# Differential attention: order at the entrance, gains on transposed heads, no idle matmuls between heads

**Trace summary.** One profiled execution on the slowest core, in us unless ns is written; L12 is line 12 of the kernel. 1 busy time (PEld: TensorE's weight loads), 2 busy tenths in 40 slices (PEclk: granted clock), 3 DMA queues, 4 the chain that ended last, 5 costly groups with the idle time before them and its releaser, 6 DMA issues.

```text
span 1443.9 us, 18459 instructions
## 1 busy us (share of the span) xinstructions
PE 1411.2 (98%) x6655; PEld 1161.3 (80%) x6655; DVE 1151.6 (80%) x1030; ACT 945.3 (65%) x831; POOL 65.8 (5%) x92
## 2 busy tenths in 40 slices
PE   7999999999989999999999999999999999999997
PEld 6867888887867788888888888888888888888885
DVE  5566455567696799898888888888888888888996
ACT  5654534344465677777777777777777777777775
POOL 0400100000031000000000000000000000001000
PEclk9999999999999999999999999999999999999999
DMA  9603655555426689999999999999999999999993
GB/s 337 234 1 117 234 174 182 196 178 172 146 89 234 247 304 361 363 382 384 365 387 384 366 371 407 362 363 404 372 365 388 382 374 374 398 353 387 422 385 118
DMA packets 127005, 435.39 MB, mean 302 GB/s; under 512 B 9040, under 2 KB 13552, under 8 KB 112624
## 3 DMA queue, kind: packets, MB, share of 16 engines
q1 hardware_dynamic: 119504, 419.33, 77.6%
q0 software_dynamic: 3200, 11.54, 2.0%
q10 hardware_dynamic: 4256, 3.92, 0.9%
HBM read 426.89 MB, written 7.87 MB: 301 GB/s over the span
## 4 chain that ended last, share of the span: by engine, by line
PE 84%; issue 8%; DVE 4%; ACT 2%; DMA 1%; POOL 0%; POOLq 0%; SPq 0%; DVEq 0%; ACTq 0%
PE ps L1675 77%; PE ps L2129 2%; PE ps L1689 1%; DVE wlo L1549 1%; DVE wlo L1010 1%; PE ps L1854 1%; DMA raw<-w_in_even 1%; ACT whi L505 1%; PE ps L1705 1%; DMA outputs<-y_f 1%; PE ps L1818 0%; PE ps L1846 0%; PE ps L2136 0%; POOL share L988 0%; DVE mx L1147 0%
## 5 line engine op out<-in xcount | busy, mean ns | idle before, releaser
L1549 DVE TENSOR_TENSOR wlo<-raw,whi 128x2048 fp32r<-128x2048 f32 x330 | 750.6, 2290 | 102.9 <-ACT whi L785 102.1
L785 ACT ACTIVATE whi<-raw 128x2048 fp32r<-128x2048 f32 x330 | 630.2, 1917 | 203.4 <-PE ps L1675 196.5
L1675 PE MATMUL ps<-whi,xghi 128*128 128x512 f32 x896 | 354.9, 396 | 2.9 <-DVE wlo L1549 2.9
L1675 PE MATMUL ps<-whi,xglo 128*128 128x512 f32 x896 | 350.0, 391 | 0.0
L1675 PE MATMUL ps<-wlo,xghi 128*128 128x512 f32 x896 | 349.6, 390 | 0.0
L1675 PEld LDWEIGHTS ps<-whi,xghi 128*128 128x128 f32 x896 | 168.6, 188 | 42.7 <-DVE wlo L1549 9.4
L1675 PEld LDWEIGHTS ps<-whi,xglo 128*128 128x128 f32 x896 | 168.5, 188 | 36.2
L1675 PEld LDWEIGHTS ps<-wlo,xghi 128*128 128x128 f32 x896 | 168.8, 188 | 33.4
L1675 PE MATMUL ps<-whi,hehi 128*128 128x512 f32 x448 | 176.2, 393 | 0.1
L1675 PE MATMUL ps<-whi,helo 128*128 128x512 f32 x448 | 174.5, 389 | 0.0
L1675 PE MATMUL ps<-wlo,hehi 128*128 128x512 f32 x448 | 174.4, 389 | 0.0
(11 more groups left out here) (299 smaller groups left out, 1145.0 us busy)
## 6 DMA issues: line engine op xcount, KB each, us to landing
raw<-w_gu_moe SPq DMA_DIRECT2D x221, 1024.0 KB, 7.1
raw<-w_down_moe SPq DMA_DIRECT2D x112, 1024.0 KB, 7.1
raw<-w_gu_dense SPq DMA_DIRECT2D x22, 1024.0 KB, 5.0
raw<-w_in_odd SPq DMA_DIRECT2D x12, 1024.0 KB, 5.0
raw<-w_down_dense SPq DMA_DIRECT2D x11, 1024.0 KB, 5.0
raw<-w_in_even SPq DMA_DIRECT2D x6, 1024.0 KB, 14.3
raw<-w_out_even SPq DMA_DIRECT2D x4, 1024.0 KB, 7.4
raw<-w_out_odd SPq DMA_DIRECT2D x4, 1024.0 KB, 5.4
```

Of the source, the lines that this page charges most:

```text
L785: nc.scalar.activation(whi[n % SPLIT][:, :], src[:, :], ACT.Copy).then_inc(s_hi, 1)
L1549: dve.tensor_tensor(wlo[n % SPLIT][:, :], src[:, :], whi[n % SPLIT][:, :].bitcast(F), ALU.subtract).then_inc(s_lo, 1)
L1675: last = pe.matmul(out, left[l], right[r], start=start and i == 0, stop=stop and i == 2)
```

**Starting point.**

- median of 3 runs: 1443.77 us (1442.35 to 1445.72)
- the profiled execution: time, span: 1445.71 us, 1443.9 us
- granted TensorE clock, mean: 0.996
- TensorE matmul busy: 1411.2 us (98%)
- VectorE busy: 1151.6 us (80%)
- ScalarE busy: 945.3 us (65%)
- DMA: 435.39 MB, mean 302 GB/s
- chain that ended last: PE 84%, issue 8%, DVE 4%, ACT 2%

**Task.**

```python
def block(start, q1b, q2b):                  # 8 heads of 128 values, two maps of 64 each
    mask = chunk_causal_mask(start, s)
    p1 = masked_softmax(jnp.einsum('bhqd,bhkd->bhqk', q1b, k1) * scale, mask)
    p2 = masked_softmax(jnp.einsum('bhqd,bhkd->bhqk', q2b, k2) * scale, mask)
    a = p1 - lam * p2
    return jnp.einsum('bhqk,bhkd->bhqd', a.astype(v.dtype), v)
o = sweep_query_blocks(block, (q1, q2))
return rms_norm(o, subln_g) * (1.0 - lambda_init)
...
h = h + from_heads(out_c) @ w_out_odd[i]
h = h + moe_swiglu(rms_norm(h, ffn_norm_g[layer]), w_router[i], w_gu_moe[i], w_down_moe[i])
```

**Change tried.** ScalarE splits tile `T_IN1 + 11` and takes the first head's exponentials ahead of its wait for the first half of the values; VectorE takes the first two heads' maxima and the first difference ahead of the split of tile `T_OUT1`. TensorE deals its value blocks out otherwise (3, 2, 1, then 3, 3, 4 in the first three heads, where it was 4, 4, then 3, 3, 2). The idle matmuls between the heads go (four ahead of the first head, two in each from the fourth on). The maxima of two maps are one instruction for each row tile. The head norm's gain is no longer multiplied on GpSimd along the free axis, but as a per-partition scale when the transposed heads are split; it comes in transposed with the other norm gains.

```diff
-        V1_PIECES = (3, 3, 2)
+        V1_PIECES = (3, 3, 4)
@@ ScalarE
+            upto(T_IN1 + 11)
+            exponentials(UNITS0)
             act.wait_ge(s_used, T_IN1 + 10)
             act.wait_ge(s_rstd, RSTD[MIX1])
             for t in range(TT):
                 copy_out(("in1", 4, t), vC[:, t, 0:CH], scale=scale_of(MIX1, t))
             upto(T_OUT1)
-            exponentials(UNITS0)
...
-                    nc.scalar.activation(xhi[:, i - 3, :], headT_bank(i - 3), ACT.Copy).then_inc(c_hi, 1)
+                    nc.scalar.activation(xhi[:, i - 3, :], headT_bank(i - 3), ACT.Copy, scale=sub_gain[:, 0:1]).then_inc(c_hi, 1)
@@ GpSimd
-                for t in range(TT):
-                    head = xn[:, t, hd * C_DV:(hd + 1) * C_DV]
-                    col = SUBLN + C_HEADS * t + hd
-                    step(pool.tensor_scalar(head, head, rstd[:, col:col + 1], None, ALU.mult))
-                settle()
                 heads = xn[:, :, hd * C_DV:(hd + 1) * C_DV]
-                pool.tensor_tensor(heads, heads, spread(g_sub, [P, TT, C_DV], 1), ALU.mult).then_inc(s_sub, 1)
+                roots = rstd[:, SUBLN + hd:SUBLN + hd + C_HEADS + 1:C_HEADS]
+                pool.tensor_tensor(heads, heads, spread(roots, [P, TT, C_DV], 2), ALU.mult).then_inc(s_sub, 1)
@@ VectorE
+            dve.tensor_scalar(sub_gain[:, 0:1], ps[:, 0, 4 * KB:4 * KB + 1], 1.0 - LAMBDA_INIT, None, ALU.mult)
             dve.tensor_copy(gT[:], ps[:, 0, 0:4 * KB]).then_inc(s_gT, 1)
...
-                for m in range(maps if u >= A_HEADS else 0):
-                    for t, (c0, c1) in enumerate(((0, 128), (128, 384))):
-                        col = 2 * m + t
-                        step(dve.reduce_max(mx[:, u, col:col + 1], ps[:, 2 * (u % 2) + m, c0:c1], AX.X))
+                b = 2 * (u % 2)
+                for t, (c0, c1) in enumerate(((0, 128), (128, 384)) if u >= A_HEADS else ()):
+                    if maps == 1:
+                        step(dve.reduce_max(mx[:, u, t:t + 1], ps[:, b, c0:c1], AX.X))
+                    else:
+                        step(dve.reduce_max(mx[:, u, t:t + 3:2], ps[:, b:b + 2, c0:c1], AX.X))
...
             maxima(UNITS0)
-            upto(T_OUT1)
             maxima(UNITS0 + 1)
             difference(UNITS0)
             for i in range(C_HEADS + 1):
...
-                if i == 1:
-                    upto(T_OUT1 + 1)
+                if i < 2:
+                    upto(T_OUT1 + i)
...
-                        dve.tensor_tensor(xlo[:, i - 3, :], headT_bank(i - 3), xhi[:, i - 3, :].bitcast(F),
-                                          ALU.subtract).then_inc(c_lo, 1)
+                        dve.scalar_tensor_tensor(xlo[:, i - 3, :], headT_bank(i - 3), sub_gain[:, 0:1],
+                                                 xhi[:, i - 3, :].bitcast(F), ALU.mult, ALU.subtract).then_inc(c_lo, 1)
...
-                    last = dve.scalar_tensor_tensor(head, head, rstd[:, col:col + 1], g_sub, ALU.mult, ALU.mult)
+                    last = dve.tensor_scalar(head, head, rstd[:, col:col + 1], None, ALU.mult)
@@ TensorE
-            v1_pieces(4)
+            v1_pieces(3)
             all_read(before_units1, (2, 3))
             scores(UNITS0 + 1)
-            v1_pieces(4)
+            v1_pieces(2)
             for u in range(UNITS0, UNITS):
                 i = u - UNITS0
                 if u + 2 < UNITS:
                     scores(u + 2)
-                if i >= 3 or i == 0:
-                    if i:
-                        pe.wait_ge(s_pT, u)
-                    keep_warm(2 if i else 4, PT_BANK)
+                if i == 0:
+                    v1_pieces(1)
                 if i:
                     pe.wait_ge(s_pT, u)
                 pe.wait_ge(s_diff, i + 1)
```

More of the change, by code:

```diff
@@ L102, in build @@
         wr = sb("wr", [P, KB, N_EXP])
-        to_512 = sb("to_512", [P, 32])
+        sub_gain = sb("sub_gain", [P, 32])
         raw = [sb(f"raw{i}", [P, 2048]) for i in range(RAW)]
@@ L107, in build @@
         h = sb("h", [P, TT, D])
-        gain_rows = sb("gain_rows", [4 * KB, P])
+        gain_rows = sb("gain_rows", [4 * KB + 1, P])
         gT = sb("gT", [P, 4 * KB])
@@ L148, in build @@
         fold = consts[0:2 * N_EXP, C_FOLD:C_FOLD + 8]
-        g_sub = small_g[:, B_QL + B_KVL:]
         with ExitStack() as reuse:
@@ L493, in _ @@
                           a["kv_norm_b"][0:1, :].to_broadcast([P, B_KVL])).then_inc(s_small, 16)
-            act.dma_start(g_sub, a["subln_g"][0:1, :].to_broadcast([P, C_DV])).then_inc(s_small, 16)
+            act.dma_start(gain_rows[4 * KB:4 * KB + 1, :], a["subln_g"][0:1, :]).then_inc(s_rows, 16)
             with nc.allow_non_contiguous_dma(reason="256 positions, the router's short rows"):
@@ L742, in _ @@
                 act.wait_ge(c_t, hd - (C_HEADS - 3) + 1)
-                nc.scalar.activation(xhi[:, hd, :], headT_bank(hd), ACT.Copy).then_inc(c_hi, 1)
+                nc.scalar.activation(xhi[:, hd, :], headT_bank(hd), ACT.Copy, scale=sub_gain[:, 0:1]).then_inc(c_hi, 1)
             upto(T_OUT1 + 3)
@@ L1101, in _ @@
             dve.wait_ge(s_rstd, 2)
-            dve.wait_ge(s_small, 48)
+            dve.wait_ge(s_small, 32)
             for t in range(TT):
@@ L1113, in _ @@
             dve.tensor_tensor(llo[:, 2, :], bank("lat1")[:, 0:S], lhi[:, 2, :].bitcast(F), ALU.subtract).then_inc(s_loT, 1)
-            step(dve.tensor_scalar(g_sub, g_sub, 1.0 - LAMBDA_INIT, None, ALU.mult))
             dve.wait_ge(s_lam_in, 64)
@@ L1348, in _ @@
                 dve.wait_ge(c_hi, hd + 1)
-                dve.tensor_tensor(xlo[:, hd, :], headT_bank(hd), xhi[:, hd, :].bitcast(F), ALU.subtract).then_inc(c_lo, 1)
+                dve.scalar_tensor_tensor(xlo[:, hd, :], headT_bank(hd), sub_gain[:, 0:1], xhi[:, hd, :].bitcast(F),
+                                         ALU.mult, ALU.subtract).then_inc(c_lo, 1)
                 if hd == C_HEADS - 3:
@@ L1739, in _ @@
             pe.wait_ge(s_consts, 16)
-            pe.wait_ge(s_rows, 32)
-            pe.transpose(ps[:, 0, 0:4 * KB], gain_rows[:, :], ident[0:4 * KB, 0:4 * KB]).then_inc(s_gfull, 1)
+            pe.wait_ge(s_rows, 48)
+            pe.transpose(ps[:, 0, 0:4 * KB + 1], gain_rows[:, :], ident[0:4 * KB + 1, 0:4 * KB + 1]).then_inc(s_gfull, 1)
             pe.wait_ge(s_x, 16 * TT)
```

**Predicted.** The prediction took the order of work across the engines to set the end, with TensorE busy to the end; savings of 3.6 + 0.4 + 1.0 = 5 us gave 1439.0 us, range 1436.2 to 1441.6.

**Outcome.** New time over old: 0.9982, so close to no change.

The changed kernel takes 1441.12 us (median of 12 runs, 1439.62 to 1442.39) where the kernel before takes 1443.66 us (12 runs): a ratio of 0.9982, 95% interval 0.9975 to 0.999, so 2.5 us faster.

A forecast was written before the change was run, and what follows sets the result against it.

The forecast's parts named there:

- GpSimd's fewer steps and the first loads are off the chain: Whole program, with the loads at its start: GpSimd's fewer steps and the first loads do not affect the time; no figure.
- The entrance: Second layer's first scores: early split and exponentials bring the first transposes 4.5 us earlier, of which 3.6 us stays.
- the moved subtraction: VectorE's 2.29 us weight subtraction, now inside the first head's step: leaves 2.4 us there, 3.6 us with closed gaps.
- The idle pairs: Two idle matmuls per head, 0.52 us on the chain: without them, from the fifth head on, perhaps 1 us in all.
- The maxima: Later heads: merged maxima, 1.06 us for four before, save perhaps 0.13 us in each head.
- the low parts: Later heads: the fused low parts take back about half of what the merged maxima save.
- The strongest way to slower: Heads without idle matmuls: TensorE's clock falls, some 10 us of work takes twice as long, 1449 us; slower: chance 0.06.
- 3.6 + 0.4 + 1.0 = 5 us: Second layer's attention: 3.6 us from the entrance, 0.4 from the maxima net of low parts, 1.0 from the idle pairs.
- 4.65 us: Entrance: the figure from which the 2.29 us subtraction was taken to leave 2.4 us in the first head's step.

**Why the prediction was right in its direction and too large in its size.**

**The main cause.** The change wins about 5.3 us in the second layer's attention and loses about 2 us at the start of the program, where a new load holds the first transpose. From the end of the first 96 products to the last block of the output projection (the two marks of what follows) the trace has 407.77 us before and 402.49 after. With the gain loaded as a column behind the other loads, so that the first transpose no longer waits for it, the kernel took 1438.44 us, 5.3 under before; the kernel before with only the row's load took 1445.35 us, 1.6 over before; the whole change took 1441.12.

**The step that failed: "GpSimd's fewer steps and the first loads are off the chain".** For the first loads this was wrong, and the prediction gave no figure for them. In the trace of before the weight tile's load, which lands at 10.82 us, set the start, and ScalarE waited 0.71 us for it. But the gain's row is the last of the small loads that the first transpose waits for, and all that follows hangs on this transpose: it moved from 7.07 to 9.90 us, past what slack there was, and the first products went from 14.51 to 16.52 us. The row has 0.5 KB and took 6.27 us from issue to landing, behind two broadcast loads of its own queue and beside megabytes of weights. The Trainium skill, "DMA: Bandwidth & Descriptors", section "Anatomy of one DMA — SWDGE (gpsimd) path", has a fixed cost of about 2.0 us for a transfer through GpSimd's path and a share by size; taken for this load on ScalarE's queue, as an estimate, it would land near 5.5 us and cost nothing. The trace has 9.77 us, and the measurement decides. For GpSimd the step does not hold by the traces either: VectorE's difference of the two maps, which is on the chain, took 1.22 us beside GpSimd's multiply by the gain and 0.75 us without it.

**The entrance was right in mechanism and undersized.** The prediction had the first transposes 4.5 us earlier and 3.6 us left after the moved subtraction. The trace has 399.59 against 404.00 us, with a start that was 0.49 us later, so 4.9 us; and with the whole change the fourth head's transposes were still 4.41 us earlier (413.33 against 417.74). With this order alone (the value blocks dealt anew, no idle matmuls ahead of the first head) some of it was given back, but less than forecast: counted from the end of the first products, the first head's transposes were 4.76 us earlier, the third's 4.80, and the fourth's, behind their idle pair, 4.13, as is the last block. The kernel was 3.9 us faster. The prediction took VectorE to limit there, by its 9.65 busy of 10 us; that figure is of 420 to 430 us. Where the 2.29 us subtraction went, from 400 to 410 us, VectorE was busy for 8.45 us before and 9.72 after: its gaps took in more than half of it.

**The idle pairs were oversized.** They were expected to give about 1 us. With them put back into the changed kernel it took 1441.15 us instead of 1441.12; the trace shows 0.41 us. A pair on the chain was read as a saving of much of its length, but other engines stood right behind it: without the pairs TensorE waits 0.63 and 0.48 us for VectorE's difference ahead of the last two heads' transposes.

**The maxima, the gain and GpSimd gave 0.7 us, partly by another way than forecast.** The prediction had 0.4 us, from maxima 0.13 us shorter in each head and half of it given back in the low parts. Between the marks are 403.64 us with the new entrance alone and 402.90 with everything but the removed idle pairs, 0.74 less. The maxima did shorten by 0.13 us. The larger movements lie beside GpSimd's multiplies: the difference went from 1.22 to 0.75 us in each of the last five heads, where GpSimd no longer multiplies by the gain beside it, and the scaling of the maxima went from 0.20 to some 0.54 us in each of the last four, where GpSimd's remaining multiply now falls. Where GpSimd is idle, in the first three heads, both kernels have 0.75 and 0.17 us. No run changed GpSimd's work alone, so this is read from the traces and not shown by a trial.

**The tail gave back 0.5 us.** From the last head's transposes to the last block of the output projection are 9.84 us before and 10.36 after, with or without the idle pairs, and 9.83 with the entrance alone. The chains show where: 0.29 us by the next block of products, ahead of which VectorE now stands idle for 0.27 us until ScalarE's high part is done, and some 0.08 us in each of two high parts and one low part, which the gain makes longer (0.47 against 0.38 us on ScalarE, 0.48 against 0.42 on VectorE).

**The strongest way to slower did not come.** Without the idle matmuls the granted clock stayed at 1.00 through the heads. The one trace in which it fell there had them all: the kernel before with only the row's load shows a mean of 0.83 from 400 to 410 us, after TensorE had waited 1.74 us for exponentials. In the kernel before the clock fell at the start: a mean of 0.83 from 10 to 20 us, which lengthened its first 96 products from 20.25 to 21.77 us. The Trainium skill, "TensorE: Matmul & The Clock Gate", section "What's actually happening", has the number of slow first matmuls vary from run to run of one kernel. The traces here are one each of several kernels: the products were slow at first after TensorE had stood idle for 2.06 us (before) and 2.08 us (the entrance alone), and not after 1.32 us (the gain as a column), though they began early in all three. Whether the run or the longer wait made the difference is not shown. So the pair of traces hides some 1.5 us of the loss at the start. It shows 5.0 us where the medians show 2.5; what makes up the other 1.0 us was not found.

**The sum.** Predicted: 3.6 + 0.4 + 1.0 = 5 us. By the traces between the marks: 4.1 for the entrance, 0.7 for the maxima, the gain and GpSimd together, 0.4 for the idle pairs, 5.3 in all (rounded terms); less 1.6 to 2.7 at the start by the timed runs. That leaves 2.6 to 3.7 us; the 2.5 us measured, with an interval of 1.4 to 3.6, lies just under the lower end. That the heads came so near to the forecast 5 us is in part luck, as its terms missed to both sides. The forecast's working also subtracts from 4.65 us where its own estimate is 4.5; no row has that figure.

**What to carry to other kernels.**

A small load that is added to a wait at the start of a program is not small there: look up when the last load of that wait lands and what hangs on it, and give a value that is needed late a wait of its own. Reordering paid because it moved a split into an engine's idle time ahead of the wait that it gated, and what it pushed back fell into gaps. Where engines are balanced, as here, what an idle matmul on the chain is worth is the distance to the next engine's end, not its own length: ten of them were worth 0.4 us. And before an engine is called off the chain, look whether an instruction on the chain takes longer where that engine works beside it, as VectorE's difference did beside GpSimd here (1.22 against 0.75 us).

**What was not expected of the hardware.**

A load of 0.5 KB took 6.27 us from issue to landing at the start (5.70 us in the experiment with the row alone), while the weights' queue moved its megabyte tiles. Two traces of the same first 96 products differ by 1.52 us by the clock alone, and the kernel whose products started earlier had the slower ones: its TensorE had stood longer between its idle matmuls and its first products (2.06 against 0.88 us). So a pair of traces can be off by as much as the whole effect, and the timed runs decide.
